# Choosing the ring place of each gather by its expected release instead of in turn

## The diff under test

A table made at build time gives each gather a place. It walks through the gathers in their order and takes the place whose expected release is earliest. A u gather is expected to hold its place until nine gathers later, a v gather until 13 gathers behind the last one of its quad. The table also holds how often the place was used before (for the landing semaphore) and which gather used it last (for GpSimd's wait). Order, sizes and number of places stay.

```diff
+U_STAY, V_STAY = 9, 13
+
+
+def places(order):
+    row = {n: key for key, n in order.items()}
+    free, had, last, out = [0] * RING, [0] * RING, [None] * RING, []
+    for n in range(len(row)):
+        kind, k = row[n]
+        at = min(range(RING), key=lambda i: (free[i], i))
+        out.append((at, had[at], last[at]))
+        end = n + U_STAY if kind == "u" else order["v", QUAD * (k // QUAD) + QUAD - 1] + V_STAY
+        free[at], had[at], last[at] = end, had[at] + 1, n
+    return out
...
         def await_tile(eng, kind, n):
-            at = order[kind, n]
-            eng.wait_ge(landed[at % RING], 16 * (at // RING + 1))
-            return ring[:, at % RING, :]
+            at, had, _ = place_of[order[kind, n]]
+            eng.wait_ge(landed[at], 16 * (had + 1))
+            return ring[:, at, :]
...
             def gather(at, table, idx):
-                if at >= RING:
-                    kind, n = gathers[at - RING]
+                at, _, before = place_of[at]
+                if before is not None:
+                    kind, n = gathers[before]
                     if kind == "u":
                         pool.wait_ge(dots_done, n + 1)
                     else:
                         pool.wait_ge(summed, n // QUAD + 1)
-                pool.indirect_dma_start(ring[:, at % RING, :], None, table,
-                                        bass.IndirectOffsetOnAxis(ap=idx, axis=0)).then_inc(landed[at % RING], 16)
+                pool.indirect_dma_start(ring[:, at, :], None, table,
+                                        bass.IndirectOffsetOnAxis(ap=idx, axis=0)).then_inc(landed[at], 16)
```

More of the change, by code:

```diff
@@ L538, in hymba_peer_program @@
         gathers = {n: kind for kind, n in order.items()}
+        place_of = places(order)
         def await_tile(eng, kind, n):
-            at = order[kind, n]
-            eng.wait_ge(landed[at % RING], 16 * (at // RING + 1))
-            return ring[:, at % RING, :]
+            at, had, _ = place_of[order[kind, n]]
+            eng.wait_ge(landed[at], 16 * (had + 1))
+            return ring[:, at, :]
         def nothing(*_):
```

## The program it belongs to

```python
top_s, pos = lax.top_k(cand, PEER_TOPK)
expert = jnp.take_along_axis(cidx, pos, axis=-1)
g = jax.nn.softmax(top_s, axis=-1)
u = u_table[expert]
hid = jax.nn.gelu(jnp.einsum('thkd,td->thk', u, xblk).astype(jnp.float32), approximate=False)
v = v_table[expert]
return jnp.einsum('thk,thkd->td', (g * hid).astype(xblk.dtype), v)
```

## Where the time went without the edit

| what | before |
|---|---|
| median of 3 runs | 3593.96 us (3590.52 to 3610.4) |
| profiled execution, its own time | 3609.25 us |
| its span | 3607.4 us |
| busy share: PE, DVE, POOL | 53%, 56%, 58% |
| gather queue (q0) | 1140.99 MB, 82.6% of 16 engines' span |
| queue q1 (weights and others) | 134.48 MB, 10.3% |
| HBM read over the span | 1274.50 MB; all traffic 356 GB/s |
| mean of one gather's issue on POOL | 965 ns (u), 969 ns (v) |

### Profiler output for the unedited kernel

One profiled execution on the slowest core, in us unless ns is written; L12 is line 12 of the kernel. 1 busy time (PEld: TensorE's weight loads), 2 busy tenths in 40 slices (PEclk: granted clock), 3 DMA queues, 4 the chain that ended last, 5 costly groups with the idle time before them and its releaser, 6 DMA issues.

```text
span 3607.4 us, 24344 instructions
## 1 busy us (share of the span) xinstructions
PE 1928.0 (53%) x7864; PEld 770.2 (21%) x7864; DVE 2037.2 (56%) x4553; ACT 312.4 (9%) x706; POOL 2106.8 (58%) x2183
## 2 busy tenths in 40 slices
PE   6975744755753457557634466567534323233446
PEld 4444311333320112232201022222201000000001
DVE  2389657567658754665584654765575644443120
ACT  2111011011100010110000010110000000000000
POOL 0045524555657666666665765666576766666665
PEclk9986876975876678768866588678765666656669
DMA  6597956998999999999998999999998999999998
GB/s 227 185 339 284 404 198 244 394 402 331 396 406 385 359 374 403 401 351 406 402 374 338 363 374 403 397 352 405 368 355 335 362 388 367 375 369 386 366 361 329
DMA packets 385837, 1285.93 MB, mean 356 GB/s; under 512 B 39408, under 2 KB 45296, under 8 KB 385712
## 3 DMA queue, kind: packets, MB, share of 16 engines
q0 software_dynamic: 313344, 1140.99, 82.6%
q1 hardware_dynamic: 69904, 134.48, 10.3%
q10 hardware_dynamic: 2464, 8.91, 0.6%
HBM read 1274.50 MB, written 9.44 MB: 356 GB/s over the span
## 4 chain that ended last, share of the span: by engine, by line
POOL 20%; DMA 11%; issue 9%; another core or an unknown queue 6%; PE 6%; DVE 2%; ACT 0%; POOLq 0%; ACTq 0%; DVEq 0%
POOL ring L678 20%; DMA ring<-in_peer_v_dram,v_idx 8%; PE ps L1267 4%; DMA ring<-in_peer_u_dram,u_idx 2%; PE ps L1319 1%; DVE ring L950 1%; PE ps L1478 0%; ACT work L916 0%; DVE x_v L985 0%; PE ps L1397 0%; PE ps L1393 0%; DVE ps L977 0%; DVE x_v L975 0%; PE ps L1275 0%
## 5 line engine op out<-in xcount | busy, mean ns | idle before, releaser
L950 DVE CUSTOM_DVE_ANT_0 ring<-ring,ps 128x1024 f32<-128x1024 f32 x1088 | 1299.3, 1218 | 976.4 <-DMA ring<-in_peer_u_dram,u_idx 860.7
L1267 PE MATMUL ps<-ring,spread 128*32 128x512 f32 x4352 | 868.7, 903 | 1222.1 <-DMA ring<-in_peer_v_dram,v_idx 1049.9
L678 POOL DMA_INDIRECT ring<-in_peer_u_dram,u_idx x1088 | 1050.2, 965 | 795.3 <-issue 295.0
L678 POOL DMA_INDIRECT ring<-in_peer_v_dram,v_idx x1088 | 1054.8, 969 | 686.7 <-issue 290.4
L1319 PE MATMUL ps<-wbuf,actT 128*128 128x512 f32 (+2 forms) x1536 | 676.2, 596 | 19.2 <-issue 16.1
L1267 PEld LDWEIGHTS ps<-ring,spread 128*32 128x32 f32 x4352 | 178.6, 143 | 1825.1 <-issue 1783.1
L1319 PEld LDWEIGHTS ps<-wbuf,actT 128*128 128x128 f32 (+1 forms) x1536 | 284.1, 190 | 422.4 <-issue 413.7
L1023 DVE MAX8 work<-work 128x8 f32<-128x128 f32 (+3 forms) x432 | 108.9, 323 | 86.4 <-ACT work L919 61.1
L1027 DVE FIND_INDEX8 work<-work 128x8 uint32<-128x128 f32 (+3 forms) x432 | 133.8, 332 | 6.4 <-issue 6.3
L748 ACT COPY spread<-weightT 128x16 f32<-128x16 f32 x64 | 14.1, 221 | 922.7 <-remote 500.4
L950 DVE DVE_READ_ACCUMULATOR2_ANT hidden<- 128x1 f32 x1088 | 89.9, 83 | 0.0
(11 more groups left out here) (155 smaller groups left out, 1252.6 us busy)
## 6 DMA issues: line engine op xcount, KB each, us to landing
wbuf<-in_w_in_dram SPq DMA_DIRECT2D x55, 1024.0 KB
wbuf<-in_peer_w_q_dram SPq DMA_DIRECT2D x40, 1024.0 KB
wbuf<-in_w_out_dram SPq DMA_DIRECT2D x20, 1024.0 KB
ring<-in_peer_u_dram,u_idx POOLq DMA_INDIRECT x1088
ring<-in_peer_v_dram,v_idx POOLq DMA_INDIRECT x1088
x_v<-x_scratch ACTq DMA_DIRECT2D x8, 512.0 KB
out_dram<-x_v ACTq DMA_DIRECT2D x8, 512.0 KB
x_in<-in_x_prompt_dram SPq DMA_DIRECT2D x7, 512.0 KB
```

Of the source, the lines that this page charges most:

```text
L678: pool.indirect_dma_start(ring[:, at % RING, :], None, table, bass.IndirectOffsetOnAxis(ap=idx, axis=0)).then_inc(landed[at % RING], 16)
L950: ch.put(v_.tensor_tensor_reduce(out=row, in0=row, in1=ux_ps, scale=1.0, scalar=0.0, op0=ALU.mult, op1=ALU.add, accum_out=hidden[:, k:k + ...
L1267: mm = pe.matmul(ps[j:j + 32, B_ACC + c, :], spread[:, at:at + 32], tile[:, 512 * c:512 * c + 512], start=(t % 32 == 0), stop=(t % 32 == 3 ...
```

## Expected

Behind the first 300 us the kernel was taken as bound by its gathers; 14 us from the first part and 11 us behind, 25 us of 3594, gave 3569 us, between 3530 and 3608.

## Timing with the edit

New time over old: 1.0145, so slower.

The changed kernel is slower: 3649.67 us median of 10 runs (3635.18 to 3659.67) against 3594.22 us for the kernel before in the same series. The ratio is 1.0145 with a 95% interval of 1.0123 to 1.0167, so the change costs about 52 us.

The account below looks back on a forecast made before the run.

Parts of the forecast that it names:

- Behind the first 300 us the kernel is bound by its gathers.: From 1200 to 1500 us, DMA share 1.01 and 199 gathers in 300 us, one every 1.5 us.
- A u place is handed on some 11 gathers later, a v place some 16 or 17.: Place reuse, always 14 gathers before: the queue runs two or three further ahead of TensorE, stops about three sooner behind VectorE.
- So the exchange should favour the kernel: GpSimd's waits for a place: 374.3 us for TensorE in 70 waits against only 123.1 us for VectorE.
- In the full stretch the waits buy nothing.: Where the DMA engines are fully busy, GpSimd's waits are hidden; they cost time only where those engines run dry.
- 25 us to be won: 14 waits at 1 us from 300 to 900 us, plus 11 us, a tenth of the later part's bound.
- the bound of 108 us: At most 108 us of DMA idleness over the 2,700 us behind 900, about 4% as from 2700 to 3000 us.
- The way to the other side: Ranking work stalls dot products, u places come due three gathers early: 106 waits longer by 0.35 us, about 3630 us; slower 0.16.

## Looking back

### Why the prediction was wrong

The main cause of the 1.45% is that the new table hands u places on after ten gathers in most cases, sooner than VectorE reliably reads them, and GpSimd, which issues in a fixed order, stands still for the unread row while the gather queue drains. Followed gather by gather in the traces, from 300 us on, its stops for u rows grew from 42 to 241 us, those for v rows shrank from 316 to 177 us, and the sum, 358 to 419 us, grew by about what the kernel lost, some 50 us. Adding only these waits to the kernel before, with its places in turn, gave a ratio of 1.0140 (1.0095 to 1.0184), the change's own 1.0145 within its interval; the same number of wait instructions on rows already read gave 0.9997.

- *"Behind the first 300 us the kernel is bound by its gathers."* Right. Busy times of GpSimd and VectorE hardly changed (2106.8 to 2106.7 us and 2037.2 to 2035.9 us), and the DMA engines had too little for longer: at most two gathers were in flight for 182 us instead of 91 between gathers 200 and 1500, and that stretch grew by 57 us.
- *"A u place is handed on some 11 gathers later, a v place some 16 or 17."* Right: 11.2 and 16.6 on average from gather 200 on. But the average hid that 626 of these 960 u places are handed on after exactly ten.
- *"So the exchange should favour the kernel"*, because GpSimd waited 374.3 us for TensorE and only 123.1 us for VectorE. This is the step that failed: it took the totals of the present waits for the prices of a longer and a shorter lease. By the profile's wait totals TensorE's fell by 112 us and VectorE's rose by 247 us; followed gather by gather, 138 us of stops for v rows were won and 199 us for u rows lost. The small total for VectorE was the result of a lease of 14 gathers, not a sign that VectorE is prompt. The trace of the kernel before holds a number that would have warned: of the 956 u rows of gathers 200 to 2159, 230 were read only after the tenth next gather had issued, all of them before gather 1500. (None was read after the fourteenth, but there the kernel before makes GpSimd wait, so that this says nothing on VectorE.) The table's stay of nine gathers fits the usual u row, not the late ones.
- *"In the full stretch the waits buy nothing."* Wrong for waits that are added; for waits taken away no run shows it by itself. From 900 to 1200 us the DMA share fell from 1.01 to 0.98 and 184 gathers issued instead of 194. A full queue does not shield the kernel from a stop of 10 to 20 us: before the change six to seven gathers were in flight on average from 900 to 1500 us, at 1.5 us each some 10 us of work by this estimate. In a stop of 11.42 us at 2325 us, which began with four in flight, traffic fell from 409 to 44 GB/s.
- *25 us to be won: 14 us of DMA idleness from 300 to 900 us, 11 us behind.* The first was not won: 317 gathers issued there after the change against 319 before, while waits for VectorE rose by 40 us and those for TensorE fell by 36 us up to 900 us. Behind, the bound of 108 us went by the 4% of one late stretch, while the DMA share was 1.00 to 1.01 from 900 to 1800 us; what the two traces show as won is 5.7 us of the loss that came back from gather 1500 to the last one.
- *The way to the other side* named the right mechanism (ranking and other dense work delays the dot products, u places come due too early, the queue stands although v places are free) and priced it at 106 waits longer by 0.35 us, 3630 us. There were 217 waits of 1.7 us (370.1 us) instead of 106 of 1.2 us, and 3649.67 us: the stops that were not there before were the term that was missed. Its chance of 0.16 was too small, and the range, which ended at 3608 us, did not even hold its 3630 us.

The rivals: applying the table only from gather 1500 on, where no u row of the old trace comes late for its new place, gave 0.9973 (0.9949 to 0.9998), so irregular places and their bookkeeping cost nothing. The number of places handed on early is not the price either, nor is the stop for VectorE alone: with an expected u stay of 11 gathers instead of 9, 206 u places are handed on after ten gathers instead of 626, GpSimd still stood 203 us for u rows, and the ratio was 1.0008 (0.9982 to 1.0034). And late rows of TensorE cost as well: with an expected u stay of 19, so that 614 of the 1016 v places from gather 200 on are handed on after 8 to 12 gathers, the kernel was 0.74% slower (0.54 to 0.95) and waits for TensorE rose to 417.1 us.

What goes with the time over all runs is the sum of GpSimd's stops for both kinds of row. Counted in one trace of each, from 300 us on, in us:

| kernel | for u rows | for v rows | in all | ratio of the time |
|---|---|---|---|---|
| the table from gather 1500 on | 48 | 289 | 337 | 0.9973 |
| places in turn, 699 waits on rows already read | 56 | 288 | 344 | 0.9997 |
| expected u stay 17 | 45 | 312 | 357 | 0.9994 |
| the kernel before | 42 | 316 | 358 | 1 |
| expected u stay 11 | 203 | 165 | 369 | 1.0008 |
| expected u stay 19 | 31 | 348 | 379 | 1.0074 |
| places in turn, the early u waits alone | 153 | 235 | 388 | 1.0140 |
| the change (expected u stay 9) | 241 | 177 | 419 | 1.0145 |

The ratio rises with the sum, but for a pair within the noise, and with neither part. These are counts of one execution each, on different chips, and not prices: the early waits alone cost as much as the change with half the added stops.

What stays open is the scale. With the milder reverse skew, the expected u stay of 17, the time was that of the kernel before (0.9994, 0.9966 to 1.0022) although laying the table over the old trace had shown 33 late v rows, 186 us. So lateness read off an old trace gave the direction for the strong skews and not the size. That rows of one quad are late together, and that a stop that begins earlier can end at the same event, may be why; it was not tested. Why the strong reverse skew costs only half of what the change does was not tried.

The Trainium skill, Perfetto Trace Analysis, section Optimization Strategy, says that a gap which repeats on the engine that should be saturated can mean that there is no room for the next tile. This trace agrees in part and shows a case beside it: of the 419 us that GpSimd stood for a place after 300 us, another place was already free in 132 us (73 of 358 us before); for that part the room was there, and the places, fixed when the kernel is built, could not use it.

### What to carry to other kernels

Where an engine issues loads in a fixed order, judge a ring's lease by the slow readers, not by the usual one: count in the trace how many rows are read after the k-th next load. Beyond the present lease such a count is zero by construction, and below it it warns of a loss without giving its size, so a new lease has to be run. A fixed number of places makes every longer lease for one kind of load a shorter one for the other, so read the lateness of both kinds before trading, and add up the stops of both. A small wait total is the result of the present slack and says nothing on what a shorter one would cost.

### Hardware behaviour that had not been expected

A DMA share of 1.02 can stand on little work: with four gathers in flight at the beginning of the 11.42 us stop, the last of them had landed 5.3 us later, at the usual pace of 1.3 to 1.5 us a gather, and the share went from 1.02 over 0.36 to 0.18 in stretches of 5 us. Added waits on semaphores that were already satisfied cost GpSimd nothing measurable: with 699 more of them the ratio was 0.9997 (0.9972 to 1.0023).
